# A hybrid encoder layer on 8 cores: the second tile of the first FFN group in three split passes, and the vector work around it in another order

## The edit

Tile 1 of group 0 (units 2 and 3) is computed in three passes of high and low parts instead of with unrounded operands; its rows are blocks (0,0), (1,0), (0,1) and (1,1), of which (0,1), called BESIDE, gets new high and low parts. The halves change order: both units' first halves, then both units' second halves. The plain blocks' rows are rounded and cut first, the sums (rows 1, 3, 4, 6) later, those of rows 4 and 6 after the results of group 0 are taken. The diagonal of the factors is made on ACT, and a third buffer holds squares. The first cuts of group 1 wait for the slots that units 2 and 3 use.

```diff
-ROW_PLAIN = {0: (0, 0), 2: (1, 0), 5: (1, 1)}
+BESIDE = ROWS
+ROW_PLAIN = {0: (0, 0), 2: (1, 0), 5: (1, 1), BESIDE: (0, 1)}
-DIRECT = ((0, 0), (0, 1), (1, 0), (1, 1), (2, 0), (2, 1), (3, 0), (3, 1))
+DIRECT = ((0, 0), (0, 1), (1, 0), (1, 1), (2, 0), (3, 0), (2, 1), (3, 1))
+TAKEN = (4, 5, 2, 3, 0, 1, 6, 7)
+DIRECT_ROWS = ((0, 2), (BESIDE, 5))
+DIRECT_SLOT = {2: 0, 3: 3}
...
             def up_direct(n):
                 s, half = DIRECT[n]
+                slot = DIRECT_SLOT[s]
+                pe.wait_ge(first_lo_done, s - 1)
                 if n == 6:
                     pe.wait_ge(rstd_done, 1)
...
-                    if (n, k) == (4, 2):
+                    if (n, k) == (5, 0):
                         row_totals()
-                    elif (n, k) == (5, 2):
+                    elif (n, k) == (5, 6):
                         spread_factors()
-                    mm = nc.tensor.matmul(bank(n)[:, 0:HN], w_raw[:, s, k * P:(k + 1) * P],
-                                          gained[:, k, half * HN:(half + 1) * HN], start=k == 0, stop=k == KT - 1)
+                    m = DIRECT_ROWS[half][k // (KT // 2)]
+                    if k % 2 == 0:
+                        row_lo_wait(pe, m, k % (KT // 2) // 2)
+                    hi, lo = row_parts(m)
+                    mm = step(bank(n)[:, 0:HN], both(f_hi, f_lo, ALL, slot, slice(k * P, (k + 1) * P)),
+                              both(hi, lo, ALL, k % (KT // 2)), k == 0, k == KT - 1)
...
+            def round_first(u):
+                f_raw_wait(act, u)
+                copy(f_hi[:, DIRECT_SLOT[u], :], f_raw(u), first_hi_done)
...
             first_squares(3)
+            round_first(2)
+            round_first(3)
             round_rows_1(4)
             row_deviation()
+            act.wait_ge(row_rcp_done, 1)
+            act.wait_ge(ident_ready, 1)
+            for r in range(LT):
+                e = nc.scalar.activation(diagonal[:, r * P:(r + 1) * P], ident[:], ACT.Copy, scale=rowcol[:, 1, r:r + 1])
+            e.then_inc(spread_done, 1)
+            round_cuts(1)
+            act.wait_ge(rstd_spread, 1)
+            copy(rstd1[:], ps[:, 6 * BANK:6 * BANK + LOC], rstd_done)
             load_table(ACT.Silu)
             round_rows_1(2)
-            act.wait_ge(rstd_spread, 1)
-            copy(rstd1[:], ps[:, 6 * BANK:6 * BANK + LOC], rstd_done)
             round_cuts(2)
             round_rows_1(2)
...
             gate_silu(0, 0)
             round_cuts(CUT - 1)
-            round_rows_1(2)
             gate_silu(0, 1)
-            act.wait_ge(s_lo_done, len(ROWS_AT))
+            round_cuts(CUT)
...
+                    if g == 1 and i < 2:
+                        round_rows_1(2)
...
+            def first_low(u):
+                dve.wait_ge(first_hi_done, u - 1)
+                cut(f_lo[:, DIRECT_SLOT[u], :], f_raw(u), f_hi[:, DIRECT_SLOT[u], :], first_lo_done)
...
             gain_rows(7)
-            sum_rows(3)
+            own_row_lo(1)
             add_first_squares(3)
+            first_low(2)
+            first_low(3)
             end_first_squares()
             own_row_lo(2)
-            sum_rows(4)
             first_factors()
             own_row_lo(2)
+            sum_rows(1)
+            low_cuts(1)
+            own_row_lo(2)
+            low_cuts(2)
+            dve.wait_ge(rstd_done, 1)
+            for n in TAKEN[:6]:
+                take_direct(n)
+            sum_rows(3)
+            own_row_lo(2)
+            for n in TAKEN[6:]:
+                take_direct(n)
+            low_cuts(CUT - 1)
+            first_forms(0)
+            first_difference(0)
+            low_cuts(CUT)
+            sum_rows(4)
             sum_rows(6)
             own_row_lo(2)
...
             own_row_lo(2)
```

More of the change, by code:

```diff
@@ L130 @@
 ROWS = 7
-ROW_PLAIN = {0: (0, 0), 2: (1, 0), 5: (1, 1)}
+BESIDE = ROWS
+ROW_PLAIN = {0: (0, 0), 2: (1, 0), 5: (1, 1), BESIDE: (0, 1)}
 ROW_SUMS = (1, 3, 4, 6)
 LAST_PAIR = (2, 3, 0, 1, 2, 3, 0, 1)
-DIRECT = ((0, 0), (0, 1), (1, 0), (1, 1), (2, 0), (2, 1), (3, 0), (3, 1))
+DIRECT = ((0, 0), (0, 1), (1, 0), (1, 1), (2, 0), (3, 0), (2, 1), (3, 1))
+PLAIN_DIRECT = 4
+TAKEN = (4, 5, 2, 3, 0, 1, 6, 7)
+DIRECT_ROWS = ((0, 2), (BESIDE, 5))
+DIRECT_SLOT = {2: 0, 3: 3}
 PHASES = []
@@ L156 @@
 WARM_UP = 12
-ROWS_AT = ((0, 0), (1, 0), (0, 1), (1, 1), (2, 0), (2, 1), (3, 0), (3, 1), (4, 0), (4, 1), (5, 0), (5, 1), (6, 0), (6, 1))
+ROWS_AT = tuple((m, chunk) for m in (0, 2, BESIDE, 5, 1, 3, 4, 6) for chunk in range(2))
+PLAIN_ROWS = 8
 C_FFN1, C_MIX, C_MEM = 0, KT, 2 * KT
@@ L452, in program @@
         d_raw = into("d_raw", [P, UPS, 2, HN])
+        into = hid_region()
+        into("beside_rows", [P, 2, HN])
+        b_hi, b_lo = into("b_hi", [P, KT // 2, HN], F32R), into("b_lo", [P, KT // 2, HN], F32R)
+        squared_2 = into("squared2", [P, 2, LOC])
         def hid_part(n):
@@ L487, in program @@
         into = act_region()
-        squared = [into(f"squared{i}", [P, 2, LOC]) for i in range(2)]
+        squared = [into(f"squared{i}", [P, 2, LOC]) for i in range(2)] + [squared_2]
+        SQUARED_IN = (0, 1, 2, 1)
         diagonal = act_region()("diagonal", [P, LOC])
@@ L534, in program @@
         f_hi_done, f_lo_done, f_used = sem("f_hi_done"), sem("f_lo_done"), sem("f_used")
+        first_hi_done, first_lo_done = sem("first_hi_done"), sem("first_lo_done")
         sum_landed = {j: sem(f"sum_landed{j}") for j in BY_DMA}
@@ L666, in row_sum, with row_parts @@
             return row_sums[:, ROW_SUMS.index(m) % 3]
+        def row_parts(m):
+            return (b_hi, b_lo) if m == BESIDE else (s_hi[:, m], s_lo[:, m])
         def whole_rows(m, chunk):
@@ L700, in unit_used @@
             def unit_used(f):
-                if f < 4:
+                if f in DIRECT_SLOT:
+                    sp.wait_ge(first_lo_done, f - 1)
+                elif f < 4:
                     sp.wait_ge(direct_done, DIRECT.index((f, 1)) + 1)
@@ L832, in up_direct @@
                 s, half = DIRECT[n]
+                slot = DIRECT_SLOT[s]
+                pe.wait_ge(first_lo_done, s - 1)
                 if n == 6:
                     pe.wait_ge(rstd_done, 1)
-                if half == 0:
-                    f_raw_wait(pe, s)
                 for k in range(KT):
-                    if (n, k) == (4, 2):
+                    if (n, k) == (5, 0):
                         row_totals()
-                    elif (n, k) == (5, 2):
+                    elif (n, k) == (5, 6):
                         spread_factors()
-                    mm = nc.tensor.matmul(bank(n)[:, 0:HN], w_raw[:, s, k * P:(k + 1) * P],
-                                          gained[:, k, half * HN:(half + 1) * HN], start=k == 0, stop=k == KT - 1)
+                    m = DIRECT_ROWS[half][k // (KT // 2)]
[4 more added lines that the diff above has]
+                              both(hi, lo, ALL, k % (KT // 2)), k == 0, k == KT - 1)
                 mm.then_inc(direct_done, 1)
@@ L877, in up @@
                         if g == 1 and part == 0:
-                            pe.wait_ge(direct_out, (6, 4, 8)[j])
+                            pe.wait_ge(direct_out, (2, 4, 8)[j])
                         elif g % 2 == 0:
@@ L964, in _ @@
             up_first()
-            for n in range(4, len(DIRECT)):
+            for n in range(PLAIN_DIRECT, len(DIRECT)):
                 up_direct(n)
@@ L1358, in first_squares @@
                     act.wait_ge(x_loaded[k], 16)
-                if i >= 2:
-                    act.wait_ge(squared_added, i - 1)
-                nc.scalar.activation(squared[min(i, 1)][:], x[:, 2 * i:2 * i + 2, :],
+                if i == 3:
+                    act.wait_ge(squared_added, 1)
+                nc.scalar.activation(squared[SQUARED_IN[i]][:], x[:, 2 * i:2 * i + 2, :],
                                      ACT.Square).then_inc(squared_done, 1)
@@ L1404, in round_cuts @@
                         act.wait_ge(f_used, cut_used(p - CUT))
+                    elif p >= 2:
+                        act.wait_ge(direct_done, DIRECT.index(({DIRECT_SLOT[u]: u for u in DIRECT_SLOT}[f_slot(p)], 1)) + 1)
                     copy(f_hi[:, f_slot(p), :], whole_cut(p), f_hi_done)
@@ L1426, in round_rows_1 @@
                         act.wait_ge(gained_done[ROW_PLAIN[m][0]], 2 * chunk + 2)
-                    copy(s_hi[:, m, 2 * chunk:2 * chunk + 2, :], whole_rows(m, chunk), s_hi_done)
+                    copy(row_parts(m)[0][:, 2 * chunk:2 * chunk + 2, :], whole_rows(m, chunk), s_hi_done)
                 rows_rounded[0] += count
+            def round_first(u):
+                f_raw_wait(act, u)
+                copy(f_hi[:, DIRECT_SLOT[u], :], f_raw(u), first_hi_done)
             first_squares(0)
-            round_rows_1(4)
+            round_rows_1(1)
             first_squares(1)
+            round_rows_1(1)
+            act.dma_start(params[:, KT:N_PAR], a["params"][:, KT:N_PAR]).then_inc(params_loaded, 16)
             first_squares(2)
```

(31 more changed lines are left out.)

## What the kernel has to compute

```python
def rms_norm(x, g):
    y = x * lax.rsqrt(jnp.mean(x * x, axis=-1, keepdims=True) + EPS)
    return y * g

def swiglu_ffn(h, w_up, w_down):           # w_up 1024 x 5632, w_down 2816 x 1024
    a, b = jnp.split(h @ w_up, 2, axis=-1)
    return (jax.nn.silu(a) * b) @ w_down

x = x + 0.5 * swiglu_ffn(rms_norm(x, ffn1_norm), ffn1_w_up, ffn1_w_down)
...                                        # conv, attention and memory branches, gates, w_out
x = x + 0.5 * swiglu_ffn(rms_norm(x, ffn2_norm), ffn2_w_up, ffn2_w_down)
return rms_norm(x, final_norm)
```

## Baseline

| | |
|---|---|
| time, median of 3 | 753.75 us (736.7 to 754.03) |
| profiled execution, its own time | 734.93 us |
| span of its slowest core | 733.1 us (730.6 to 733.1) |
| PE busy | 722.2 us (99%) |
| DVE busy | 608.7 us (83%) |
| ACT busy | 411.4 us (56%) |
| chain that ended last | PE 93%, DVE 3% |

### Profiler output for the unedited kernel

The page is one execution under the profiler, slowest core; times in us unless marked ns, Lnnn a source line. Parts: engine busy times, 40 slices in busy tenths (PEclk is TensorE's granted clock), DMA queues, the critical chain, the costliest instruction groups (busy, mean ns, idle before and its releaser), DMA issues.

```text
span 733.1 us, 11249 instructions; the slowest of 8 cores (730.6 to 733.1 us)
## 1 busy us (share of the span) xinstructions
PE 722.2 (99%) x4342; PEld 657.8 (90%) x4342; DVE 608.7 (83%) x846; ACT 411.4 (56%) x573; POOL 40.4 (6%) x53
## 2 busy tenths in 40 slices
PE   8999999999999999999999999999999999999996
PEld 6789999999999999999999998999887776778885
DVE  4977889788878887888788989799569879799996
ACT  3544645563356325642564444552367886788885
POOL 0011011001100110011000000000000000000000
PEclk9999999999999999999999999999999999999999
DMA  8775775676567656865694764893229999999992
GB/s 252 212 144 113 204 161 126 172 183 148 126 175 191 145 117 173 203 146 117 169 218 111 207 209 150 230 322 115 73 54 317 326 343 313 326 325 318 334 319 73
DMA packets 48317, 145.84 MB, mean 199 GB/s; under 512 B 4616, under 2 KB 4744, under 8 KB 48008
## 3 DMA queue, kind: packets, MB, share of 16 engines
q1 hardware_dynamic: 38448, 111.95, 48.6%
q0 software_dynamic: 6480, 23.60, 18.1%
q10 hardware_dynamic: 3336, 9.59, 4.4%
HBM read 144.59 MB, written 3.15 MB: 202 GB/s over the span
## 4 chain that ended last, share of the span: by engine, by line
PE 93%; DVE 3%; ACT 1%; DMA 1%; issue 1%; SPq 0%; DVEq 0%; ACTq 0%
PE ps L786 27%; PE ps L788 27%; PE ps L787 27%; PE ps L1015 2%; PE ps L842 2%; PE ps L854 2%; DMA w_raw<-weights 1%; PE ps L1271 1%; PE ps L1087 1%; DVE w_lo L609 1%; PE ps L1155 1%; PE ps L1180 1%; ACT w_hi L1344 1%; PE ps L1217 0%; DVE f_lo L1811 0%
## 5 line engine op out<-in xcount | busy, mean ns | idle before, releaser
L786 PE MATMUL ps<-s_hi,f_hi 128*128 128x320 f32 x560 | 173.9, 310 | 0.0
L788 PE MATMUL ps<-s_hi,f_lo 128*128 128x320 f32 x560 | 173.0, 309 | 0.0
L787 PE MATMUL ps<-s_lo,f_hi 128*128 128x320 f32 x560 | 173.0, 309 | 0.0
L1811 DVE TENSOR_TENSOR f_lo<-w_raw,f_hi 128x1024 fp32r<-128x1024 f32 x107 | 129.7, 1221 | 45.2 <-ACT f_hi L1353 45.1
L1353 ACT ACTIVATE f_hi<-w_raw 128x1024 fp32r<-128x1024 f32 x107 | 110.9, 1055 | 70.4 <-PE ps L788 40.3
L787 PEld LDWEIGHTS ps<-s_lo,f_hi 128*128 128x128 f32 x560 | 105.2, 188 | 0.1
L786 PEld LDWEIGHTS ps<-s_hi,f_hi 128*128 128x128 f32 x560 | 105.1, 188 | 0.1
L788 PEld LDWEIGHTS ps<-s_hi,f_lo 128*128 128x128 f32 x560 | 105.1, 188 | 0.0
L786 PE MATMUL ps<-d_hi,f_hi 128*128 128x320 f32 x312 | 96.5, 309 | 0.8 <-DVE x L1976 0.8
L609 DVE TENSOR_TENSOR w_lo<-w_raw,w_hi 128x1024 fp32r<-128x1024 f32 x75 | 90.5, 1221 | 7.4 <-ACT w_hi L1344 6.3
L788 PE MATMUL ps<-d_hi,f_lo 128*128 128x320 f32 x312 | 96.4, 309 | 0.0
(11 more groups left out here) (235 smaller groups left out, 1239.4 us busy)
## 6 DMA issues: line engine op xcount, KB each, us to landing
w_raw<-weights SPq DMA_DIRECT2D x152, 512.0 KB, 9.0
w_wide<-weights SPq DMA_DIRECT2D x54, 512.0 KB, 11.2
w_raw<-weights POOLq DMA_DIRECT2D x45, 512.0 KB, 8.8
x<-x_in SPq DMA_DIRECT2D x8, 320.0 KB, 8.5
bias_rows<-rel_ext ACTq DMA_DIRECT2D x4, 640.0 KB
bias<-bias_rows ACTq DMA_DIRECT2D x8, 320.0 KB, 7.7
gates<-b_gate ACTq DMA_DIRECT2D x1, 1536.0 KB, 10.4
w_raw<-weights SPq DMA_DIRECT2D x4, 256.0 KB, 8.7
```

What stands on the lines that cost most here:

```text
L786: nc.tensor.matmul(dst, sh, mh, start=start, stop=False, skip_group_check=chained)
L787: nc.tensor.matmul(dst, sh, ml, start=False, stop=False, skip_group_check=chained)
L788: return nc.tensor.matmul(dst, sl, mh, start=False, stop=stop, skip_group_check=chained)
L1811: nc.vector.tensor_tensor(f_lo[:, f_slot(p), :], whole_cut(p), f_hi[:, f_slot(p), :].bitcast(F32), ALU.subtract).then_inc(f_lo_done, 1)
```

## Timing with the edit

The kernel needs nearly the same time, 0.41% more.

Over eight runs each, the changed kernel takes 739.16 us (737.9 to 740.05) and the kernel before 736.5 us (734.9 to 754.03). The ratio is 1.0041, with a 95% interval of 1.0028 to 1.0054: slower by 0.4%, some 3 us.

The account below looks back on a forecast made before the run. TensorE (PE) was taken to bound the kernel where the change acts; -3.4 + 1.1 + 2.8 gave +0.5 us, and the forecast was 737.5 us, between 732 and 755.

Parts of the forecast that it names:

- only TensorE time removed, or a new wait of TensorE, moves the end: From group 0 into group 1, TensorE runs without a gap and bounds the kernel, so nothing else changes the time.
- The saving of the form: Tile 1's 32 products: three split passes each instead of one unrounded product, 14.1 against 17.5 us, 3.4 us less at best.
- The wait at the start of tile 1: Unit 2's low part ends near 27 us while TensorE wants it at 25.8, costing about 1.1 us.
- TensorE's arrival at the fifth product: Group 1: TensorE would be at its fifth product at about 57.3 us, against about 59 before.
- The wait before the fifth product: Group 1: DVE's added work delays the fifth weight cut to 59 to 61 us, a new wait of 2 to 3.5 us.
- The step that failed outright: Behind group 1's fifth product, TensorE should be as before, since DVE catches up; no further cost.
- a sum of +0.5 us: Whole kernel: -3.4 us saved, +1.1 us wait at tile 1, +2.8 us wait before group 1's fifth product.

## Looking back

### Why the prediction was wrong

The main cause: the three-pass tile saves TensorE 2.6 us, but the order that came with it makes TensorE wait 3.2 us on seven cores and 3.9 on the slowest before group 1's fifth product, and on six of eight cores TensorE then runs at 1.2 instead of 2.4 GHz for some us, which costs the slowest 2.6 us more and the other five 1.6. On the slowest core -2.6 + 0.6 + 3.9 + 2.6 = +4.5 us; its span is 4.4 us above that of the slowest core before, and the time grew by 0.4% (739.16 against 736.5 us).

- That only TensorE time removed, or a new wait of TensorE, moves the end, held. TensorE is busy 722.4 us against 722.2, and the difference of the spans is accounted for by its own timeline.
- The saving of the form, forecast as 3.4 us, was mis-sized: it measured 2.6. The step read 0.55 us for an unrounded product from a row of 44 records that took 12.01 us; that length runs 0.4 us past the start of the next pass, at 45.05. By starts, the 32 products took 45.05 - 25.83 less 2.2 us for the products of ones, 17.0 us, or 0.53 each, against 32 x 3 x 0.147 = 14.1 us, 0.147 being the time from one rounded pass to the next. That is 2.9 us; what stands between the passes took 2.5 us instead of 2.2. The Trainium skill, "FP8 and Floating Point Precision", section "TensorE Precision Notes", gives true fp32 four passes through the array. By that, 0.53 / 4 is an estimate of 0.133 us a pass; no record here shows the four singly. The measured saving of three rounded passes, 0.44 us, on one unrounded product, 0.53 us, is 17%, not a quarter.
- The wait at the start of tile 1, forecast as 1.1 us, was 0.36 to 1.09.
- TensorE's arrival at the fifth product was put at 57.3 us. Its own terms, 59 - 3.4 + 1.1, give 56.7; on the slowest core it was 57.6.
- The wait before the fifth product, forecast as 2 to 3.5 us, was 3.2 on seven cores, 3.9 on the eighth. Its cause was named rightly: with the sums and cuts of rows 4 and 6 left out, the wait was gone, the clock stayed at 1.00, and the median core ended at 730.4 us against 732.1 for the kernel before. But the sum knew only DVE as its maker. When the low part alone was moved ahead, 1.94 us of wait stayed, because ACT's copies of the fourth product's results stood behind two weight roundings; with those copies ahead too, 0.30 us were left. Two waits came later in its place, 0.28 us at 64.25 and 0.77 at 82.85, the second of them for a weight's low part from DVE.
- The step that failed outright: the wait before the fifth product was booked at its length, and the clock behind it at nothing. The forecast had TensorE "as before" behind it, and the kernel before shows 1.00 in every stretch of its first 100 us. With nothing changed in the kernel before but a wait of 4.51 us in that place, all eight cores fell to 0.50, and the median core lost 7.4 us. The term that the sum lacked measured 2.6 us on the slowest core of the changed kernel. The Trainium skill, "TensorE: Matmul & The Clock Gate", Part 1, "The HAM clock gate", says that an idle TensorE is put at 1.2 GHz and comes back when it is busy again. By that rule the trace agrees on six cores, on the slowest with 1.00 before the wait, 0.50 behind it and 1.00 from 67.16 us on; the other two stayed at 1.00 through the same wait.
- The number: a sum of +0.5 us was set on the lowest time given, 736.7 us, and became 737.5. Beside the median that was given, 753.75 us, that reads as a gain of 2%, which no term of the sum bore out. The sum itself said a little slower; the kernel is 0.41% slower.
- Order or form: with the new order and the old unrounded tile the ratio was 1.0025 (1.0012 to 1.0038), with a wait of 1.6 us and no fall of the clock. That run lacks the form's cuts on DVE too. The form brings TensorE to the wait sooner by its 2.6 us less the 0.4 to 1.1 us that it waits at the tile's start. The wait is longer by about that, 3.2 against 1.6 us: the saving turned into wait and, on most cores, into half clock.

What stays open: whether the form gains anything with all the work in place. With the wait before the fifth product down to 0.30 us, on a chip where both kernels ran below full clock, it took 776.53 against 779.33 us, but its two cores nearest to full clock took 747.9 against 747.8. The 1.7 us that the median core gained with rows 4 and 6 left out may in part come from the work left out, and no run at full clock tells. Why cores 0 and 5 kept their clock through the same 3.2 us isn't known either.

### What to carry to other kernels

When an engine that is busy without a gap is made faster, look up what it will reach early: list for the next few products the time at which each input and each freed bank is there, on every engine's queue, as the one that comes last hides the next. Price a new wait of TensorE at its length plus what the clock takes behind it, here 1.6 to 2.9 us more on each core where it fell. A wait that is taken away at one product can come back at a later one, so look on until the engine that feeds is idle again. Take the length of a stream from start to start, not from the busy time of a group of records.

### What the runs showed of the hardware

- After waits of 1.6 us no core at full clock fell to 1.2 GHz (six looked at); after 1.94 us two of six did; after 3.2 to 3.9 us six of eight; after 4.51 us all eight. Each count is of one execution. Cores with the same wait of 1.94 us had spans of 732.4 and 734.4 us at the median without and with the fall; by the starts of the passes it cost 1.6 us of this.
- The clock stayed at 0.50 for 5.6 us on core 4 and for some 3.5 us on five others, while TensorE had no gap.
- With 320 columns an unrounded fp32 product takes 0.53 us from start to start, and rounded passes start every 0.147 us, 0.44 us for three, and every 0.267 us at half clock.
